# Attention stage of a hybrid decoder step: scores issued ahead of the probability turns over 64 rows, four q/k/v buffers, value tiles loaded from GpSimd's queue

## The chip, the cores and the metric

The kernel runs on one core of a Trainium2 chip, as one launch. The metric is the device time of that launch in microseconds; three runs of the kernel before gave a median of 3432.28 (3430.13 to 3432.78). The engines are TensorE (PE, with its weight loads as PEld), VectorE (DVE), ScalarE (ACT), GpSimd (POOL) and SyncE (SP), which issues most of the DMAs.

## What is computed

One inference step of a decoder trunk with two layers, for a prompt of 1024 tokens and eight sample tokens (1032 columns in all, width 1024, all in float32). Layer 0 is attention in three groups of 8 heads of 64, with window and dilation (128, 1), (512, 4) and (2048, 16), followed by a SwiGLU feed-forward; layer 1 is retention and another SwiGLU. The part that the change touches is the attention of the prompt:

```
for g in range(3):                                 # dilations 1, 4, 16
    s = einsum('nbqhd,nbkhd->nbhqk', q_blocks, k_band)      # blocks of 128 queries, 256 keys
    s = where(0 <= dist <= n_rel and kpos >= 0, s, -inf)
    m = max(s); p = exp(s - m); l = sum(p)
    acc = einsum('nbhqk,nbkhd->nbqhd', p, v_band)
o = combine(acc, m, l over the three groups)       # then the output projection
```

The sample tokens attend to cached keys and values: for each of 8 samples the kernel multiplies 211 cached keys (two tiles of 128 and 83 rows, 512 wide) by the sample's query, sums per head, and goes on from there after the prompt's attention.

## The kernel before

The stages follow one another: a norm, the q/k/v projection (weights in 1 MB units, each issued by GpSimd's DMA queue into one of three slots, split by ScalarE and VectorE into a high and a low half), attention of the prompt with the sample's scores beside it, the combination of the three groups, output projection, feed-forward, retention, feed-forward. The projection leaves q, k and v in DRAM (`qkv_dram`), so that attention can read them back with a stride.

**Attention** has 24 units (`AU`), 8 for each group; a unit is 128 queries of all 8 heads. `AT_PREV` says whether a unit also sees the block of keys before its own: units 1 to 7, and 9, 11, 13, 15; for these the scores are 128 x 256 for each head, for the others 128 x 128. Units 16 to 23 (dilation 16) hold two residues of 64 tokens, loaded in two pieces, with the mask `maskD`. In the text "step a" is what the engines do between the accumulator of unit a-1 and that of unit a: the probabilities and values of unit a, and the turns, scores and masks of unit a+1.

What each engine does in a step, in the order of its own queue:
- TensorE (`at_step`, L905): `turn` of unit a+1 (four transposes of keys into PSUM bank 1, L854, four of queries into bank 0, L862; the queries wait until the accumulator of unit a-1 has left bank 0); `turn_p` 0 and 1 (transposes of the probabilities of two heads each into banks 6 and 7, L886); `scores` of unit a+1 (L874); `turn_p` 2 and 3; `values` (L900) into bank 0. Every float32 matmul of scores and values appears as two records in the trace, a transpose as one.
- VectorE: `keys` (copies of the turned keys, L1152, and of the upper half of the queries, L1154), copy of turn 0, the sample's products (L1187) and sums (L1190) in steps 0 to 7, `masked` (four mask adds from PSUM, L1163), copy of turn 2, `maxima` (one reduction, L1171), copy of the accumulator (L1205).
- ScalarE: `queries` (copy of the lower half, L630), four `exps` of unit a (heads 4 to 7, L637), copies of turns 1 and 3 (L648, L650), four `exps` of unit a+1 (heads 0 to 3).
- SyncE: loads of the queries and keys of unit a+2 once the queries of unit a are turned, of the values of unit a+1 once `values` of the step before is done, store of the accumulator, loads of a sample's keys and queries. There are two buffers in `qkv`, one for each parity.

The queries stand in `aq` as 8 tiles of 128 rows, one for each head; a head occupies 64 rows and the other 64 are zero, set once by a memset. So each score matmul contracts over 128 rows. The units run in loops of two (`AT_RUNS`), with units 0, 7, 14, 15, 22 and 23 written out; in a loop the waits compare semaphores with registers. GpSimd only issues the weight loads here, in one loop over units of weights; its elementwise work (L326, L328) is in the retention stage.

Of the kernel before, what the change touches and what calls it, by code (L numbers as in the profile page):

```python
# [38 lines left out]
P = 128  # L39
# [15 lines left out]
NB = 6  # L55
# [23 lines left out]
AT_RUNS = [(0, 1, 1), (1, 2, 3), (7, 1, 1), (8, 2, 3), (14, 2, 1), (16, 2, 3), (22, 2, 1)]  # L79
# [19 lines left out]
def trunk(nc, x, w, c, kv_cache, state_in, y, kv_p, kv_s, ret_p, ret_s, scratch):  # L99
# [56 lines left out]
    oH = sb("oH", [P, 4, T], F32R, A)  # L156
    oL = sb("oL", [P, 4, T], F32R, A)
# [8 lines left out]
    qkv = sb("qkv", [P, 2, 3, AW], scope=B2)  # L166
    aq = sb("aq", [P, H, P], scope=B2)
# [5 lines left out]
    B2 = ExitStack()  # L173
    cb = sb("cb", [P, CS, G, H, DH + 2], scope=B2)
# [74 lines left out]
    aqk_loaded = [sem(f"aqk_loaded{b}") for b in range(2)]  # L249
    av_loaded = [sem(f"av_loaded{b}") for b in range(2)]  # L250
    q_turned, k_turned, aq_ready, aq_ready2, ak_ready, aq_zeroed = (sem(n) for n in ("q_turned", "k_turned", "aq_ready", "aq_ready2", "ak_ready", "aq_zeroed"))
# [48 lines left out]

    with nc.Block() as block:

        @block.gpsimd
        def _(pool):
# [12 lines left out]
            with pool.Fori(1, first) as r:  # L317
                for s in range(SLOTS):
                    load(r, s)
# [15 lines left out]
        def _(sp):  # L335
# [28 lines left out]
            def pieces(src, a):  # L364


                g, i = a // 8, a % 8
                if g == 0:
                    return [(slice(0, P), src[i * P:(i + 1) * P, :])]
                if g == 1:  # L370
                    return [(slice(0, P), src.rearrange("(l r) n -> r l n", r=4)[i // 2, i % 2 * P:(i % 2 + 1) * P, :])]
                by_residue = src.rearrange("(l r) n -> r l n", r=16)
                return [(slice(q * 64, (q + 1) * 64), by_residue[2 * i + q, :, :]) for q in range(2)]

            def at_load(a, tensors, loaded):
                for s in tensors:
                    for part, src in pieces(qkv_dram[a // 8, s, NS:T, :], a):
                        sp.dma_start(qkv[part, a % 2, s, :], src).then_inc(loaded[a % 2], 16)
# [23 lines left out]
            for a in range(2):  # L402
                at_load(a, (0, 1), aqk_loaded)
                at_load(a, (2,), av_loaded)
# [145 lines left out]
        def _(act):  # L550
# [76 lines left out]
            def queries(f, i):  # L627

                act.wait_ge(q_turned, i * 2 + (f + 1))
                act.activation(aq[0:DH, 0:4, :], ps[0:DH, 0, :].rearrange("p (c t) -> p c t", c=4), ACT.Copy).then_inc(aq_ready, 1)  # L630

            def exps(f, i, half):

                act.wait_ge(m_ready, i * 2 + (f + 1))
                for x in range(half * H // 2, (half + 1) * H // 2):
# [4 lines left out]
            def at_step(a, i):  # L640
                if a + 1 < AU:
                    queries(a + 1, i)
                exps(a, i, 1)
                for q in (1, 3):
                    act.wait_ge(p_turned, i * 8 + (4 * a + q + 1))
                    src = ps[:, 7, :].rearrange("p (x h t) -> p x h t", x=2, h=2)
                    if AT_PREV[a]:
                        act.activation(pt[:, 2 * q:2 * q + 2, :, :], src, ACT.Copy).then_inc(pt_ready2, 1)  # L648
                    else:
                        act.activation(pt[:, 2 * q:2 * q + 2, 1, :], src[:, :, 1, :], ACT.Copy).then_inc(pt_ready2, 1)  # L650
                if a + 1 < AU:
                    exps(a + 1, i, 0)

            act.wait_ge(table_loaded, 32)
            act.wait_ge(aq_zeroed, 1)
            queries(0, 0)
            exps(0, 0, 0)
            for first, n, turns in AT_RUNS:
                if turns == 1:
                    for a in range(first, first + n):  # L660
                        at_step(a, 0)
                else:
                    with act.Fori(0, turns) as i:
                        for a in range(first, first + n):
                            at_step(a, i)
# [111 lines left out]
        def _(pe):  # L777
# [69 lines left out]
            def turn(f, i):  # L847

                k = f % 2
                pe.wait_ge(aqk_loaded[k], i * (32 * AT_PIECES[f]) + 32 * sum(AT_PIECES[k:f + 1:2]))  # L850
                if f:
                    pe.wait_ge(ak_ready, i * 2 + f)
                for p in range(4):
                    mm = pe.transpose(ps[:, 1, p * P:(p + 1) * P], qkv[:, k, 1, p * P:(p + 1) * P], ident[:, :])  # L854
                mm.then_inc(k_turned, 1)
                if f >= 2:
                    pe.wait_ge(acc_ready, i * 2 + (f - 1))
                if f == 1:
                    pe.wait_ge(aq_ready, 1)
                    pe.wait_ge(aq_ready2, 1)  # L860
# [4 lines left out]
            def scores(f, i):  # L865

                pe.wait_ge(aq_ready, i * 2 + (f + 1))
                pe.wait_ge(aq_ready2, i * 2 + (f + 1))
                pe.wait_ge(ak_ready, i * 2 + (f + 1))
                if f:  # L870
                    pe.wait_ge(s_masked, i * 8 + 4 * f)
                for x in range(H):
# [3 lines left out]
                    if x in (3, 7):  # L876
                        mm.then_inc(s_done, 1)

            def turn_p(a, i, q):

                pe.wait_ge(p_ready, i * 16 + (8 * a + 2 * q + 2))
                if a or q >= 2:
                    pe.wait_ge((pt_ready, pt_ready2)[q % 2], i * 4 + (2 * a + q // 2))
                for x in (2 * q, 2 * q + 1):
                    for hf in ((0, 1) if AT_PREV[a] else (1,)):
                        mm = pe.transpose(ps[:, 6 + q % 2, (x % 2) * 256 + hf * P:(x % 2) * 256 + (hf + 1) * P],  # L886
# [3 lines left out]
            def values(a, i):  # L890

                k = a % 2
                halves = (0, 1) if AT_PREV[a] else (1,)
                pe.wait_ge(av_loaded[k], i * (16 * AT_PIECES[a]) + 16 * sum(AT_PIECES[k:a + 1:2]))
                for q in range(4):
                    pe.wait_ge((pt_ready, pt_ready2)[q % 2], i * 4 + (2 * a + q // 2 + 1))
                    for x in (2 * q, 2 * q + 1):
                        hd = 2 * (x % 4) + x // 4
                        for hf in halves:
                            mm = pe.matmul(ps[:, 0, x * DH:(x + 1) * DH], pt[:, x, hf, :],  # L900
                                           qkv[:, (k + 1 + hf) % 2, 2, hd * DH:(hd + 1) * DH],
# [3 lines left out]
            def at_step(a, i):  # L905
                if a + 1 < AU:
                    turn(a + 1, i)
                turn_p(a, i, 0)
                turn_p(a, i, 1)
                if a + 1 < AU:  # L910
                    scores(a + 1, i)
                turn_p(a, i, 2)
                turn_p(a, i, 3)
                values(a, i)

            for b in range(NB):
                pe.wait_ge(drained[b], drain(J_WO - NB + b))
            turn(0, 0)
            scores(0, 0)
            for first, n, turns in AT_RUNS:  # L920
                if turns == 1:
                    for a in range(first, first + n):
                        at_step(a, 0)
                else:
                    with pe.Fori(0, turns) as i:
                        for a in range(first, first + n):
                            at_step(a, i)
# [146 lines left out]
        def _(dve):  # L1074
# [75 lines left out]
            def keys(f, i):  # L1150
                dve.wait_ge(k_turned, i * 2 + (f + 1))
                dve.tensor_copy(ak[:, f % 2, :, :], ps[:, 1, :].rearrange("p (c t) -> p c t", c=4)).then_inc(ak_ready, 1)  # L1152
                dve.wait_ge(q_turned, i * 2 + (f + 1))
                dve.tensor_copy(aq[DH:P, 4:8, :], ps[DH:P, 0, :].rearrange("p (c t) -> p c t", c=4)).then_inc(aq_ready2, 1)  # L1154

            def masked(f, i):
# [3 lines left out]
                for q in range(4):  # L1160
                    if q % 2 == 0:
                        dve.wait_ge(s_done, i * 4 + (2 * f + q // 2 + 1))
# [3 lines left out]
            def maxima(f, i):  # L1166

                k = f % 2
                dve.wait_ge(acc_stored[k], i * (16 * AT_PIECES[f]) + (16 + 16 * sum(AT_PIECES[k:f:2])))
                dve.wait_ge(s_masked, i * 8 + (4 * f + 4))  # L1170
# [403 lines left out]
```

## Time and profile before

| | |
|---|---|
| median of 3 runs | 3432.28 us (3430.13 to 3432.78) |
| span of the profiled execution, which is the only time it has | 3431.7 us |
| granted TensorE clock, mean | 0.981 |
| busy PE / PEld / DVE / ACT / POOL | 3302.9 / 3141.1 / 1647.8 / 878.4 / 112.3 us |
| chain that ended last, by engine | PE 90%, DVE 6%, issue 1%, DMA 1%, ACT 1%, SPq 1% |
| chain, by line | L801 (projections) 79%; L874 2%, L900 1%, L886 1% |
| attention stage, first turn to last accumulator copy | 519.5 to 748.8 us |

Times count from the start of the span. Busy is the time in which an engine executed anything; a matmul record also lasts longer than the distance to the next one, as matmuls are pipelined. A clock of 1.00 in a stretch means that TensorE had its full 2.4 GHz all the time, 0.50 would be 1.2 GHz. In a timeline, consecutive instructions of one line are merged into one row with a count.

### The profile page before, as it was taken

What the parts mean: (1) busy time and instruction counts of PE and PEld (TensorE: products, weight loads), DVE (VectorE), ACT (ScalarE), POOL (GpSimd) and SP (SyncE); (2) the same over time, 40 slices, a digit from 0 to 9 for tenths busy, and PEclk for the clock granted to TensorE, in tenths of its full rate; (3) what the DMA queues carried; (4) which work ended last, traced back from release to release, by engine and by line L of the source; (5) the groups of instructions that cost most, each with busy time, mean ns of one, the idle gap of its engine ahead of it and who ended that gap; (6) DMA issues with size and microseconds to landing.
All of it is one profiled execution on the core that took longest, in us unless ns stands there. A gap on an engine that the chain in (4) does not pass through costs nothing.

```text
span 3431.7 us, 57622 instructions
## 1 busy us (share of the span) xinstructions
PE 3302.9 (96%) x21956; PEld 3141.1 (92%) x21956; DVE 1647.8 (48%) x3356; ACT 878.4 (26%) x2294; POOL 112.3 (3%) x191
## 2 busy tenths in 40 slices
PE   7999998879999999999999999899999999999999
PEld 6999998856999999999999999867787999999999
DVE  7755648765633443344512212077666633443343
ACT  4433434542311111112211121133333311111110
POOL 0000000000000000000000000011111000000000
PEclk9999999988999999999999999999999999999999
DMA  4222225356511111111222222375654111111111
GB/s 148 95 77 92 77 81 175 120 154 256 196 49 37 49 51 47 37 50 61 75 91 83 95 95 83 103 235 191 196 177 135 38 49 37 39 59 49 37 37 49
DMA packets 166095, 326.32 MB, mean 95 GB/s; under 512 B 20209, under 2 KB 99777, under 8 KB 149881
## 3 DMA queue, kind: packets, MB, share of 16 engines
q1 hardware_dynamic: 148232, 195.33, 17.1%
q0 software_dynamic: 17712, 128.98, 10.7%
q8 instruction: 95, 1.56, 0.2%
q14 instruction: 56, 0.45, 0.0%
HBM read 250.28 MB, written 101.76 MB: 103 GB/s over the span
## 4 chain that ended last, share of the span: by engine, by line
PE 90%; DVE 6%; issue 1%; DMA 1%; ACT 1%; SPq 1%; DVEq 0%; ACTq 0%; PEldq 0%
PE ps L801 79%; PE ps L1045 2%; PE ps L1037 2%; PE ps L874 2%; PE ps L1029 1%; PE ps L900 1%; PE ps L1026 1%; DVE un L1095 1%; DVE hL L1086 1%; DVE al L1171 1%; PE ps L886 1%; DVE rt L1089 1%; PE ps L785 0%; PE ps L1012 0%; PE ps L1051 0%
## 5 line engine op out<-in xcount | busy, mean ns | idle before, releaser
L801 PE MATMUL ps<-hH,wH 128*128 128x344 f32 x2880 | 923.3, 321 | 15.7 <-DVE hL L1086 12.0
L801 PE MATMUL ps<-hH,wL 128*128 128x344 f32 x2880 | 921.6, 320 | 0.0
L801 PE MATMUL ps<-hL,wH 128*128 128x344 f32 x2880 | 920.7, 320 | 0.0
L801 PEld LDWEIGHTS ps<-hH,wH 128*128 128x128 f32 x2880 | 543.8, 189 | 18.8 <-issue 16.2
L801 PE MATMUL ps<-wH,hH 128*128 128x256 f32 x1872 | 529.5, 283 | 16.4 <-DVE qn L1136 7.1
L801 PEld LDWEIGHTS ps<-hH,wL 128*128 128x128 f32 x2880 | 543.1, 189 | 0.0
L801 PEld LDWEIGHTS ps<-hL,wH 128*128 128x128 f32 x2880 | 542.2, 188 | 0.0
L801 PE MATMUL ps<-wH,hL 128*128 128x256 f32 x1872 | 528.5, 282 | 0.0
L801 PE MATMUL ps<-wL,hH 128*128 128x256 f32 x1872 | 527.3, 282 | 0.0
L1080 DVE TENSOR_TENSOR wL<-raw,wH 128x2048 fp32r<-128x2048 f32 x123 | 281.3, 2287 | 507.4 <-ACT wH L557 507.4
L557 ACT ACTIVATE wH<-raw 128x2048 fp32r<-128x2048 f32 x123 | 233.1, 1912 | 706.8 <-PE ps L801 702.2
L1318 DVE TENSOR_TENSOR us<-ps,gs 128x344 f32<-128x344 f32 x132 | 68.2, 517 | 708.5 <-PE ps L801 708.5
L801 PEld LDWEIGHTS ps<-wH,hH 128*128 128x128 f32 x1872 | 355.3, 190 | 17.6 <-issue 10.3
L801 PEld LDWEIGHTS ps<-wH,hL 128*128 128x128 f32 x1872 | 355.9, 190 | 0.0
L801 PEld LDWEIGHTS ps<-wL,hH 128*128 128x128 f32 x1872 | 355.0, 190 | 0.0
L801 PE MATMUL ps<-hidH,wL 128*128 128x344 f32 x1056 | 338.9, 321 | 0.0
L801 PE MATMUL ps<-hidL,wH 128*128 128x344 f32 x1056 | 338.6, 321 | 0.0
L801 PE MATMUL ps<-hidH,wH 128*128 128x344 f32 x1056 | 337.3, 319 | 0.0
L1329 DVE TENSOR_TENSOR xT<-ps,xT 128x344 f32<-128x344 f32 x528 | 260.6, 514 | 133.2 <-PE ps L801 132.4
L692 ACT ACTIVATE gs<-ps 128x344 f32<-128x344 f32 x132 | 60.0, 458 | 721.8 <-PE ps L801 721.6
L801 PEld LDWEIGHTS ps<-hidL,wH 128*128 128x128 f32 x1056 | 199.0, 188 | 0.0
L801 PEld LDWEIGHTS ps<-hidH,wH 128*128 128x128 f32 x1056 | 198.3, 188 | 0.0
(167 smaller groups left out, 3882.6 us busy)
## 6 DMA issues: line engine op xcount, KB each, us to landing
raw<-in_w POOLq DMA_DIRECT2D x123, 1024.0 KB, 5.1
qkv_rows<-ot SPq DMA_DIRECT2D x144, 128.0 KB, 1.7
zS<-in_state_in SPq DMA_DIRECT2D x32, 512.0 KB, 4.9
ret_s<-zS SPq DMA_DIRECT2D x32, 512.0 KB, 6.0
kv_s<-in_cache SPq DMA_DIRECT2D x2, 8160.0 KB
qkv<-qkv_rows SPq DMA_DIRECT2D x48, 256.0 KB, 3.6
g_cols<-rw SPq DMA_DIRECT2D x48, 172.0 KB, 1.9
v_rows<-rw SPq DMA_DIRECT2D x64, 128.0 KB, 1.9
```

The source lines that it names most:

```text
L557: act.activation(wH[:, s, :], raw[:, s, :], ACT.Copy).then_inc(hi_ready[s], 1)
L692: act.activation(gs[:, p % 3, :], ps[:, jg % NB, 0:TS], ACT.Silu).then_inc(drained[jg % NB], 1)
L801: mm = pe.matmul(out, lhs[k][a], rhs[k][b], start=(k == 0 and q == 0), stop=(k == n - 1 and q == 2))
L874: mm = pe.matmul(ps[:, 2 + x // 2, (x % 2) * 256 + hf * P:(x % 2) * 256 + (hf + 1) * P], aq[:, x, :], ak[:, (f + 1 + hf) % 2, x % 4, :], s ...
L886: mm = pe.transpose(ps[:, 6 + q % 2, (x % 2) * 256 + hf * P:(x % 2) * 256 + (hf + 1) * P], sc[:, a % 2, x, hf * P:(hf + 1) * P], ident[:, :])
L900: mm = pe.matmul(ps[:, 0, x * DH:(x + 1) * DH], pt[:, x, hf, :], qkv[:, (k + 1 + hf) % 2, 2, hd * DH:(hd + 1) * DH], start=(hf == halves[0 ...
L1026: mm = pe.matmul(out, rv[:, ch % RS, e * P:(e + 1) * P], sT[:, k, :], start=True, stop=(ch == 0))
L1037: mm = pe.matmul(ps[:, 2 + f, :], kd[:, k, f, :], rv[:, ch % RS, :], start=True, stop=True)
L1045: mm = pe.matmul(ps[0:NS, 7, :], zm[:, f, ch, :], zS[:, ch % RS, f, :], start=(ch == 0 and f == 0), stop=(ch == NS - 1 and f == 1))
L1080: tt(wL[:, s, :], raw[:, s, :], wH[:, s, :], ALU.subtract).then_inc(lo_ready[s], 1)
L1318: tt(us[:, p % 2, :], ps[:, ju % NB, 0:TS], gs[:, p % 3, :], ALU.mult).then_inc(drained[ju % NB], 1)
L1329: tt(xT[:, d, tok(t)], ps[:, j % NB, 0:TS], xT[:, d, tok(t)], ALU.add).then_inc(drained[j % NB], 1)
```

## The change

TensorE issues the whole of `turn` and `scores` of unit a+1 first, then the four turns of probabilities, then the values. The queries are copied by ScalarE alone, all 128 rows, into 4 tiles that hold two heads each; a score matmul contracts over the 64 rows of its head (`rows`), and the heads go in the order 0, 4, 1, 5, 2, 6, 3, 7, so that upper and lower rows alternate. Masks and maxima come in two halves in that order, and the probabilities are turned in the order of their pairs 0, 2, 1, 3. ScalarE does four exps of unit a, the queries of unit a+1, two exps, the copy of turn 1, two exps, the copy of turn 3. `qkv` has four buffers; queries and keys of unit a+4 are loaded by SyncE after the accumulator's store, the values of unit a+3 by GpSimd's queue after the values of unit a. GpSimd also takes the sample's products from VectorE; the sums stay there and follow the maxima. All 24 units are written out, without loops. The tensors `oH` and `oL` move to the scope of the combination, which makes room.

```diff
-    qkv = sb("qkv", [P, 2, 3, AW], scope=B2)
-    aq = sb("aq", [P, H, P], scope=B2)
+    qkv = sb("qkv", [P, QS, 3, AW], scope=B2)
+    aq = sb("aq", [P, 4, P], scope=B2)
...
+QS = 4
+HEAD_ORDER = (0, 4, 1, 5, 2, 6, 3, 7)
+TURN_ORDER = (0, 2, 1, 3)
+EXP_ORDER = (0, 1, 4, 5, 2, 3, 6, 7)
...
@@ gpsimd
+            for a in range(QS):
+                v_load(a)
...
+            for a in range(AU - QS + 1):
+                if a < NS:
+                    k = a % 2
+                    pool.wait_ge(b_loaded[k], 16 * 8 * (a // 2 + 1))
+                    for tl, n in ((0, P), (1, 83)):
+                        pool.tensor_tensor(bK[0:n, k, tl, :], bK[0:n, k, tl, :], bQ[0:n, k, tl, :], ALU.mult).then_inc(b_prod, 1)
+                if a >= 1:
+                    pool.wait_ge(pv_done, a + 1)
+                    v_load(a + QS - 1)
+            load(mixing, 2)
...
@@ sync
             for a in range(AU):
-                if a + 2 < AU:
-                    sp.wait_ge(q_turned, a + 1)
-                    at_load(a + 2, (0, 1), aqk_loaded)
-                if 1 <= a < AU - 1:
-                    sp.wait_ge(pv_done, a + 1)
-                    at_load(a + 1, (2,), av_loaded)
                 sp.wait_ge(acc_ready, a + 1)
                 for part, dst in pieces(acc_dram[a // 8], a):
                     sp.dma_start(dst, al[part, a % 2, :, :].rearrange("p h n -> p (h n)")).then_inc(acc_stored[a % 2], 16)
+                if a + QS < AU:
+                    qk_load(a + QS)
...
@@ scalar
+                act.wait_ge(m_ready, 2 * a + 1)
+                exps(a, EXP_ORDER[0:4])
                 if a + 1 < AU:
-                    queries(a + 1, i)
+                    queries(a + 1)
+                act.wait_ge(m_ready, 2 * a + 2)
+                exps(a, EXP_ORDER[4:6])
+                turned_odd(a, 1)
+                exps(a, EXP_ORDER[6:8])
+                turned_odd(a, 3)
...
@@ tensor
+                for n, x in enumerate(HEAD_ORDER):
+                    rows = slice(x // 4 * DH, (x // 4 + 1) * DH)
                     for hf in ((0, 1) if AT_PREV[f] else (1,)):
                         mm = pe.matmul(ps[:, 2 + x // 2, (x % 2) * 256 + hf * P:(x % 2) * 256 + (hf + 1) * P],
-                                       aq[:, x, :], ak[:, (f + 1 + hf) % 2, x % 4, :], start=True, stop=True)
+                                       aq[rows, x % 4, :], ak[rows, (f + 1 + hf) % 2, x % 4, :], start=True, stop=True)
...
+            for a in range(AU):
+                if a + 1 < AU:
+                    turn(a + 1)
+                    scores(a + 1)
+                for n in range(4):
+                    turn_p(a, n)
+                values(a)
...
@@ vector
+            for a in range(AU):
                 if a + 1 < AU:
+                    keys(a + 1)
+                    masked(a + 1, 0)
+                turned_even(a, 0)
+                if a + 1 < AU:
+                    masked(a + 1, 1)
+                turned_even(a, 2)
+                if a + 1 < AU:
+                    maxima(a + 1, 0)
+                    maxima(a + 1, 1)
                 if a < NS:
+                    sample_scores(a)
+                dve.wait_ge(pv_done, a + 1)
```

## Rows read from the trace of the kernel before

**Rows 1.** Stretches: us, PE, PEld, DVE, ACT, POOL busy (x instructions), clock, DMA share, GB/s
```profile
539.20:551.10 11.90, 11.15 (x86) 11.15 (x87) 10.36 (x16) 5.90 (x20) 0.00 (x0) 0.86 0.46 142
551.10:604.60 53.50, 51.59 (x442) 48.57 (x441) 51.22 (x71) 27.95 (x96) 0.00 (x0) 1.00 0.59 180
...
613.90:692.40 78.50, 67.91 (x547) 63.04 (x545) 53.30 (x81) 40.79 (x156) 0.00 (x0) 0.96 0.37 113
692.40:740.80 48.40, 42.45 (x336) 37.74 (x334) 38.23 (x71) 29.07 (x126) 0.00 (x0) 1.00 0.48 143
740.80:748.10 7.30, 5.04 (x24) 4.15 (x24) 1.51 (x4) 3.75 (x18) 0.00 (x0) 0.77 0.24 74
```

**Rows 2.** VectorE's timeline, accumulator copies: start, us, line, out<-in [idle before]
```profile
539.22 0.68 DVE L1205 COPY al<-ps 128x512 f32<-128x512 f32 x1
...
551.08 0.69 DVE L1205 COPY al<-ps 128x512 f32<-128x512 f32 x1 [0.31 <-PE ps L900]
...
604.59 0.69 DVE L1205 COPY al<-ps 128x512 f32<-128x512 f32 x1 [0.25 <-PE ps L900]
...
613.85 0.69 DVE L1205 COPY al<-ps 128x512 f32<-128x512 f32 x1 [0.96 <-PE ps L900]
...
692.37 0.69 DVE L1205 COPY al<-ps 128x512 f32<-128x512 f32 x1 [1.91 <-PE ps L900]
...
740.75 0.69 DVE L1205 COPY al<-ps 128x512 f32<-128x512 f32 x1
...
748.08 0.69 DVE L1205 COPY al<-ps 128x512 f32<-128x512 f32 x1 [3.99 <-PE ps L900]
```

**Rows 3.** TensorE's timeline, one step with previous keys in both units
```profile
562.51 0.66 PE L862 MATMUL ps<-ident,qkv 128*128 128x128 f32 x4 [0.34 <-DVE al L1205]
563.00 1.33 PE L886 MATMUL ps<-ident,sc 128*128 128x128 f32 x8
564.23 3.83 PE L874 MATMUL ps<-ak,aq 128*128 128x128 f32 x32
567.90 1.04 PE L886 MATMUL ps<-ident,sc 128*128 128x128 f32 x8
568.78 3.68 PE L900 MATMUL ps<-qkv,pt 128*128 128x64 f32 x32
```

**Rows 4.** TensorE's timeline, one step without previous keys
```profile
694.70 2.05 PE L874 MATMUL ps<-ak,aq 128*128 128x128 f32 x16 [0.49 <-ACT aq L630]
696.59 0.60 PE L886 MATMUL ps<-ident,sc 128*128 128x128 f32 x4
697.02 2.01 PE L900 MATMUL ps<-qkv,pt 128*128 128x64 f32 x16
```

**Rows 5.** ScalarE's timeline: exp and turn copy with and without previous keys, queries' copy
```profile
562.55 0.49 ACT L637 ACTIVATE sc<-sc,al 128x256 f32<-128x256 f32 x1
...
568.98 0.60 ACT L648 ACTIVATE pt<-ps 128x512 f32<-128x512 f32 x1 [2.43 <-PE ps L886]
...
693.81 0.59 ACT L630 ACTIVATE aq<-ps 64x512 f32<-64x512 f32 x1 [1.66 <-PE ps L862]
694.31 0.39 ACT L637 ACTIVATE sc<-sc,al 128x128 f32<-128x128 f32 x1
...
697.22 0.38 ACT L650 ACTIVATE pt<-ps 128x256 f32<-128x256 f32 x1 [1.01 <-PE ps L886]
```

**Rows 6.** VectorE's timeline, the same step as rows 3: sample's sums, masks, maxima
```profile
565.73 1.27 DVE L1190 TENSOR_REDUCE bS<-bK 128x512 f32 x2
566.92 2.47 DVE L1163 TENSOR_TENSOR sc<-ps,maskP 128x512 f32<-128x512 f32 x4
...
569.91 2.27 DVE L1171 TENSOR_REDUCE al<-sc 128x8 f32<-128x2048 f32 x1
```

**Rows 7.** TensorE's waits, 515 to 760: releaser, us in total, times, longest
```profile
PE ps L854 <- DMA qkv<-qkv_rows: 7.6, 4, 5.9
```

**Rows 8.** GpSimd by line and shape, whole span: count, busy us, mean ns, idle before
```profile
L326 POOL TENSOR_TENSOR rsq<-rsq 128x256 f32<-128x256 f32 x32 | 24.4, 764 | 233.7 <-ACT rsq L749 233.7
```

More of the change, by code:

```diff
@@ L316, in _, with v_load @@
             first = U_RO // SLOTS + 1
-            with pool.Fori(1, first) as r:
+            mixing = U_WO // SLOTS + 1
+            with pool.Fori(1, mixing) as r:
+                for s in range(SLOTS):
+                    load(r, s)
+            load(mixing, 0)
+            load(mixing, 1)
+            def v_load(a):
+                for part, src in pieces(qkv_dram[a // 8, 2, NS:T, :], a):
+                    pool.dma_start(qkv[part, a % QS, 2, :], src).then_inc(av_loaded[a % QS], 16)
+            pool.wait_ge(job_done, J_WO)
+            pool.wait_ge(rope_done, G * 4 * MT)
+            for b in range(NB):
+                pool.wait_ge(stored[b], 16 * ((G - 1) * QKV_J // NB + 1))
+            for a in range(QS):
+                v_load(a)
+            for b in range(NB):
+                pool.wait_ge(stored[b], 16 * (G * QKV_J // NB + 1))
+            for a in range(AU - QS + 1):
[8 more added lines that the diff above has]
+            load(mixing, 2)
+            with pool.Fori(mixing + 1, first) as r:
                 for s in range(SLOTS):
@@ L401, in _ @@
                 sp.wait_ge(stored[b], 16 * ((G - 1) * QKV_J // NB + 1))
[L402 to L404 removed]
+            for a in range(QS):
+                qk_load(a)
             for b in range(NB):
@@ L624, in _, with queries, exps @@
                             act.activation(ot[:, b, :], ps[:, b, 0:HC], ACT.Copy).then_inc(drained[b], 1)
[L627 to L635, printed above, removed]
+            def queries(f):
+                act.wait_ge(q_turned, f + 1)
+                act.activation(aq[:, :, :], ps[:, 0, :].rearrange("p (c t) -> p c t", c=4), ACT.Copy).then_inc(aq_ready, 1)
+            def exps(f, xs):
+                for x in xs:
                     w_ = sc[:, f % 2, x, (0 if AT_PREV[f] else P):2 * P]
@@ L638, in exps, with turned_odd @@
                                    accum_out=al[:, f % 2, x, DH + 1:DH + 2]).then_inc(p_ready, 1)
-            def at_step(a, i):
-                if a + 1 < AU:
-                    queries(a + 1, i)
[L643 to L665, printed above, removed]
+            def turned_odd(a, n):
+                q = TURN_ORDER[n]
+                act.wait_ge(p_turned, 4 * a + n + 1)
+                src = ps[:, 7, :].rearrange("p (x h t) -> p x h t", x=2, h=2)
+                if AT_PREV[a]:
+                    act.activation(pt[:, 2 * q:2 * q + 2, :, :], src, ACT.Copy).then_inc(pt_ready2, 1)
+                else:
+                    act.activation(pt[:, 2 * q:2 * q + 2, 1, :], src[:, :, 1, :], ACT.Copy).then_inc(pt_ready2, 1)
+            act.wait_ge(table_loaded, 32)
+            queries(0)
+            for a in range(AU):
+                act.wait_ge(m_ready, 2 * a + 1)
+                exps(a, EXP_ORDER[0:4])
+                if a + 1 < AU:
+                    queries(a + 1)
[4 more added lines that the diff above has]
+                turned_odd(a, 3)
             act.wait_ge(b_step, 2)
@@ L900, in values @@
                             mm = pe.matmul(ps[:, 0, x * DH:(x + 1) * DH], pt[:, x, hf, :],
-                                           qkv[:, (k + 1 + hf) % 2, 2, hd * DH:(hd + 1) * DH],
+                                           qkv[:, (k - 1 + hf) % QS, 2, hd * DH:(hd + 1) * DH],
                                            start=(hf == halves[0]), stop=(hf == 1))
                 mm.then_inc(pv_done, 1)
[L905 to L914, printed above, removed]
             for b in range(NB):
                 pe.wait_ge(drained[b], drain(J_WO - NB + b))
[L918 to L927, printed above, removed]
+            turn(0)
+            scores(0)
+            for a in range(AU):
[5 more added lines that the diff above has]
+                values(a)
             pe.wait_ge(b_scored, NS)
@@ L1174, in turned_p, with maxima @@
-            def turned_p(a, i, q):
-                dve.wait_ge(p_turned, i * 8 + (4 * a + q + 1))
+            def maxima(f, half):
+                k, w0 = f % 2, 0 if AT_PREV[f] else P
+                if half == 0:
+                    dve.wait_ge(acc_stored[k], 16 + 16 * sum(AT_PIECES[k:f:2]))
+                dve.wait_ge(s_masked, 4 * f + 2 * half + 2)
+                for par in range(2):
+                    x = slice(4 * par + 2 * half, 4 * par + 2 * half + 2)
+                    mx = dve.tensor_reduce(al[:, k, x, DH:DH + 1], sc[:, k, x, w0:2 * P], AX.X, ALU.max, negate=True)
+                mx.then_inc(m_ready, 1)
@@ L1207, in _, with sample_scores @@
-            dve.wait_ge(job_done, J_WO)
-            dve.memset(aq[:, :, :], 0.0).then_inc(aq_zeroed, 1)
-            dve.wait_ge(table_loaded, 32)
-            dve.wait_ge(aq_zeroed, 1)
-            keys(0, 0)
-            masked(0, 0)
-            maxima(0, 0)
-            for first, n, turns in AT_RUNS:
-                if turns == 1:
-                    for a in range(first, first + n):
-                        at_step(a, 0)
-                else:
-                    with dve.Fori(0, turns) as i:
-                        for a in range(first, first + n):
-                            at_step(a, i)
+            def sample_scores(b):
+                for tl, n, done in ((0, P, b_red), (1, 83, b_scored)):
+                    dve.wait_ge(b_prod, 2 * b + tl + 1)
+                    dve.tensor_reduce(bS[0:n, tl, b, :], bK[0:n, b % 2, tl, :].rearrange("p (h d) -> p h d", h=H), AX.X, ALU.add)\
+                        .then_inc(done, 1)
@@ new lines, in _ @@
+            dve.wait_ge(table_loaded, 32)
+            keys(0)
+            for half in range(2):
+                masked(0, half)
+                maxima(0, half)
+            for a in range(AU):
+                if a + 1 < AU:
+                    keys(a + 1)
[4 more added lines that the diff above has]
+                turned_even(a, 2)
+                if a + 1 < AU:
+                    maxima(a + 1, 0)
+                    maxima(a + 1, 1)
+                if a < NS:
+                    sample_scores(a)
+                dve.wait_ge(pv_done, a + 1)
+                dve.tensor_copy(al[:, a % 2, :, 0:DH], ps[:, 0, :].rearrange("p (x d) -> p x d", x=H)).then_inc(acc_ready, 1)
```

122 lines of the change are left out of this document (48 added, 74 removed).

## The prediction

> **What bounds the kernel now.** I read the busy shares first (TensorE 96% of the span, next VectorE 48%), then the chain that ended last. Outside the attention stage both are the big projections, which the diff doesn't touch; so only the 233 us from the first turns of keys (519.5) to the last accumulator copy (748.8) can move, and what follows that copy is the same code. In that stage I read the stretches [rows 1], the step clock that the 24 accumulator copies give [rows 2], and one step instruction by instruction [rows 3 to 6].
>
> In steps 2 to 6 (unit and next unit both with previous keys) TensorE is busy 51.6 of 53.5 us and VectorE 51.2 [rows 1]: both are full, no transfer is late, and five steps take 604.59 - 551.08 = 53.5, or 10.70 each [rows 2]. On TensorE a step is an unbroken train: turn of queries (562.51), turns 0 and 1 of the probabilities (563.00), 32 score records (564.23 to 567.90), turns 2 and 3, 32 value records (568.78 to 572.30) [rows 3]. The first two turns stand between the turn of queries and the scores, and so cover ScalarE's copy of the queries.
>
> Group 1 (steps 8 to 15, units alternately without and with previous keys) takes 692.37 - 613.85 = 78.5 us, 9.8 a step; TensorE is busy 67.9 of 78.5. Group 2 takes 6.9 a step (48.4 over seven), TensorE busy 42.5 of 48.4 [rows 1, 2]. All waits of TensorE for q/k tiles are 7.6 us in four pieces, 5.9 of it the very first load [rows 7]: the two-deep buffers cost at most 1.7 us.
>
> **The change, part by part.** *Order on TensorE.* Turn of queries, scores, four turns of probabilities, values. I follow one step from the end of the values, t = 0, both units with previous keys. VectorE's copy of the accumulator ends and is seen at 0.75 (in group 1's last step 692.37 to about 693.1) [rows 2]; turn of queries 0.66 [rows 3]; now nothing is left to run under the queries' copy, so 0.59 for it [rows 5] and about 0.2 until the scores start (aq ready 694.40 by [rows 5], scores 694.70 in [rows 4], 0.3; 0.2 taken since the waits no longer go through loop registers). With 0.05 for signals the scores start at 2.25. They take 3.67 [rows 3] if they run as now: 5.92. Turns 0 and 1, 0.88 (567.90 to 568.78), and 0.2 until the last has landed and is seen: 7.00. Then ScalarE's queue decides: it holds copy of turn 1, exps of heads 6 and 7, copy of turn 3, in that order, and the first waits for turn 1, which now stands behind the scores. Copy 0.60, two exps 2 x 0.49 [rows 5]: 8.60. Turn 3 (0.06 + 0.44): 9.10. Values 3.52 + 0.17 until they have landed: 12.8. By the same rows the old step comes out at 0.75 + 0.49 + 1.23 + 3.67 + 0.88 + 3.52 + 0.2 = 10.74, against the measured 10.70, so the method holds. VectorE in the new step: eight 0.6 us items (keys, masks, two copies, accumulator), maxima about 2.3, sample sums 1.2: 8.3 of 12.8, not the bound [rows 6].
>
> Neither with previous keys (group 2): 2.25 + scores 1.89 + two turns 0.43 + 0.2 + copy 0.38 + two exps 0.77 + 0.06 + 0.22 + values 2.01 = 8.2 [rows 4, 5]. With, next without: scores 1.89 in the first sum, 11.0. Without, next with: TensorE's sum is 10.0, but VectorE still has to finish the second masks and 2.3 us of maxima before the accumulator copy; from the first turn's landing (6.35) that is 0.33 + 1.2 + 0.33 + 2.3 = 10.5 [rows 6]. A pair of group 1: 21.5.
>
> Sum against [rows 2]: step 1 and the five after it 6 x 12.8 - 65.4 = +11.4; step 7 11.0 - 9.3 = +1.7; group 1 4 x 21.5 - 78.5 = +7.5; group 2 7 x 8.2 - 48.4 = +9.0. The last step shrinks: before, 16 exps and sums in a row stand ahead of its turns (7.33 us in all, the granted clock 0.77 [rows 1]); now half the exps are done a step earlier: 0.43 + 0.2 + 0.38 + 0.77 + 0.06 + 0.22 + 2.01, and 0.3 in which ScalarE is still at the middle exps, = 4.4, so -2.9 (zero if the clock falls further). The first step I take as unchanged: its maxima come by halves, but its turns now wait behind 32 scores; -2.5 to +1. Together +26.7.
>
> *Scores over 64 rows, heads alternating between the upper and lower rows.* No row of before shows two matmuls on separate row halves at once. Bounds: nothing gained (3.67 and 1.89), or exactly half (1.83 and 0.95); a loss is possible too if switching from 128 to 64 rows and back drains the array, at most the 0.17 by which a record outlasts the next one's start, twice a step. I take nothing gained: all single-row trains here, transposes, scores and values alike, advance at about 0.11 us a record whatever their width (64 or 128 columns) [rows 3], which looks like the weight load and not the moving rows.
> The page TensorEngine Tiling (Array Packing) of the Trainium skill, Key Properties, says that different tiles can execute weight loads and matmuls in parallel, and that a change of tiling mode drains TensorE. By the first sentence the scores would shrink as in rivals 1 and 2 below; no run here shows either yet.
>
> *Half copy of queries off VectorE, products of the sample keys to GpSimd.* About 0.6 and 1.2 us a step off VectorE, whose 8.3 are hidden. GpSimd's only elementwise row is 0.76 us for 128x256 [rows 8]; a product has twice that, so 0.8 to 1.5 each, two a step, done by t = 4 and needed at t = 11: hidden. Before a slow product could hold the accumulator copy it would have to cost five times the row.
>
> *Four buffers, value tiles on GpSimd's queue, loops unrolled.* Loads run three steps ahead: SyncE's four q/k pieces and two stores now follow the accumulator copy, the value loads wait behind GpSimd's products and the values of the step before; neither is needed for 20 us. Gain: the 1.7 us, already gone in group 2's 8.2. GpSimd's next weight load (slot 2) is issued after the stage, as its slot only comes free then anyway. Unrolling takes the register waits away (0.1 a step, used above) and adds instruction loads, taken as nothing; steps 14 and 15, unrolled already, ran like their neighbours.
>
> So 3431.7 (span of the profiled execution, 0.6 below the median) + 26.7 + 0.6 = 3459.
>
> **Rivals.**
> 1. The halves overlap where the stream passes from one half to the other. The stream is head 0 (two key halves, two records each), head 4, head 1: four records on one half, then four on the other, in order, so one of four is hidden: 3.67 to 2.75, and 1.89 to 0.95 where there are two and two. Steps 11.9, 10.05, 9.6 and 7.3: +5.9, +0.8, +0.1, +2.5, -2.9 = +6.4, so 3438. For it: the heads are alternated and write different banks. Against: the 0.11 us floor above.
> 2. The halves overlap fully, scores at half everywhere. Steps 10.95, 10.05, 8.7, 7.3: +0.3, +0.8, -3.5, +2.5, -2.9, first step -1.5: -4.3, so 3428, not slower. It decides from about 45% off the score time on; the queries' copy and the exps behind turn 1 stay in the way, so even this is within 0.2%, barely.
> 3. TensorE's clock falls in the new gaps (0.8 before the scores, about 1.3 before turn 3). Before, the step at 539 ran at 0.86 and took 11.9 instead of 10.7 [rows 1, 2]: 1.2 a step. In every one of 22 steps that is +26 on top: 3485. Against: group 1 has gaps of that size and kept 0.96.
> 4. The buffers were the point and the order costs nothing: at most 1.7 us, 3431. The rows leave no room for that, as the queries' copy loses its cover in any case.
>
> **How the numbers follow.** Forecast 0.50, rival 1 0.30, rival 2 0.11, rival 3 0.07, rival 4 0.02. The range takes in rival 1 and a few clock falls (some ten at 1.2 us): 3433 to 3473; the forecast's own range is 3450 to 3473. A difference under 0.2% (6.9 us) can't be told from no change. Faster: a third of rival 2 and of 4, and what I have overlooked, 0.07. Same: the rest of them and half of rival 1, 0.22. Slower: 0.71.
>
> **What would show it.** Accumulator copies 12.8 apart in group 0, 21.5 a pair in group 1 and 8.2 in group 2; ahead of the scores an idle of 0.7 to 0.8 ended by ScalarE's copy of queries, ahead of turn 3 about 1 us ended by ScalarE's exps; VectorE no longer busy 96% in steps 2 to 6; no wait for q/k tiles after the first. I am wrong if the 32 score records take well under 3.7 us, if turn 3 doesn't wait for ScalarE, or if the last wait of a step is a product or a value tile.

## The result and the profile after

The changed kernel takes 3440.42 us (median of 11 runs, 3435.07 to 3443.06) against 3432.18 before (11 runs): a ratio of 1.0020, 95% interval 1.0012 to 1.0027. So it is slower, as forecast, but by 8.2 us and not by 26.7. The profiled execution has a span of 3439.8.

First the stretches of the kernel after, with the columns of [rows 1], from accumulator copy to accumulator copy: step 1, steps 2 to 7, group 1, and group 2 with the last step.

```profile
541.74:555.13 13.39, 11.65 (x90) 10.28 (x89) 8.71 (x15) 5.82 (x19) 0.00 (x0) 0.77 0.39 125
555.13:621.40 66.27, 53.34 (x514) 47.27 (x513) 49.66 (x84) 34.39 (x114) 18.48 (x18) 1.00 0.52 162
621.40:700.55 79.15, 60.84 (x546) 52.04 (x545) 48.70 (x96) 40.98 (x152) 5.33 (x10) 0.96 0.36 113
700.55:756.25 55.70, 41.02 (x360) 33.12 (x358) 35.09 (x87) 33.29 (x143) 6.19 (x12) 1.00 0.39 115
```

In steps 2 to 7 TensorE is busy 53.34 of 66.27 us, where it was full before [rows 1]: the new order has opened gaps on it. VectorE is no longer full either (49.66).

The accumulator copies again give the step clock (VectorE's timeline, columns of [rows 2]).

```profile
541.74 0.69 DVE L1222 COPY al<-ps 128x512 f32<-128x512 f32 x1 [0.16 <-PE ps L925]
...
555.13 0.69 DVE L1222 COPY al<-ps 128x512 f32<-128x512 f32 x1 [0.24 <-PE ps L925]
...
566.34 0.69 DVE L1222 COPY al<-ps 128x512 f32<-128x512 f32 x1 [0.24 <-PE ps L925]
...
611.18 0.69 DVE L1222 COPY al<-ps 128x512 f32<-128x512 f32 x1 [0.24 <-PE ps L925]
...
621.40 0.69 DVE L1222 COPY al<-ps 128x512 f32<-128x512 f32 x1 [1.59 <-PE ps L925]
...
700.55 0.69 DVE L1222 COPY al<-ps 128x512 f32<-128x512 f32 x1 [3.15 <-PE ps L925]
...
752.00 0.69 DVE L1222 COPY al<-ps 128x512 f32<-128x512 f32 x1 [0.88 <-PE ps L925]
...
756.25 0.69 DVE L1222 COPY al<-ps 128x512 f32<-128x512 f32 x1 [2.21 <-PE ps L925]
```

The table takes the stage apart by these copies; e1, e5, e2 and e8 are runs of the next section. "Projection to first turn" runs from the start of ScalarE's last copy of the projection (513.61 before, 514.80 after) to the first turn of keys.

| us | before | after | e1 | e5 | e2 | e8 |
|---|---|---|---|---|---|---|
| projection to first turn | 5.85 | 8.90 | 9.39 | 5.79 | 8.98 | 8.52 |
| first turn to first copy | 19.76 | 18.04 | 19.02 | 16.13 | 15.38 | 15.52 |
| step 1 | 11.86 | 13.39 | 14.32 | 10.92 | 12.29 | 11.44 |
| steps 2 to 6 | 53.51 | 56.05 | 64.30 | 50.90 | 52.02 | 46.31 |
| step 7 | 9.26 | 10.22 | 11.07 | 9.45 | 8.80 | 8.80 |
| group 1 | 78.52 | 79.15 | 89.95 | 71.33 | 69.43 | 69.46 |
| group 2, seven steps | 48.38 | 51.45 | 57.43 | 45.97 | 43.99 | 45.54 |
| last step | 7.33 | 4.25 | 4.50 | 7.18 | 6.28 | 4.34 |
| sum | 234.47 | 241.45 | 269.98 | 217.67 | 217.17 | 209.93 |

After minus before is 241.45 - 234.47 = 7.0. The rest of the 8.1 between the two profiled spans is the projection, which ended 1.2 later in this execution; the ten profiled executions of this study have that end anywhere from 511.68 to 515.93 under the same projection code, so no step of the change is behind it.

Then one step between units with previous keys, as [rows 3], and the scores of one without, as [rows 4] (TensorE's timeline of the kernel after).

```profile
557.28 2.16 PE L896 MATMUL ps<-ak,aq 64*128 64x128 f32 x32 [0.69 <-ACT aq L658]
559.37 1.09 PE L909 MATMUL ps<-ident,sc 128*128 128x128 f32 x8
560.90 0.63 PE L909 MATMUL ps<-ident,sc 128*128 128x128 f32 x4 [0.44 <-DVE pt L1192]
562.12 0.66 PE L909 MATMUL ps<-ident,sc 128*128 128x128 f32 x4 [0.60 <-ACT sc L664]
562.62 3.68 PE L925 MATMUL ps<-qkv,pt 128*128 128x64 f32 x32
566.14 0.61 PE L877 MATMUL ps<-ident,qkv 128*128 128x128 f32 x4
567.18 0.63 PE L884 MATMUL ps<-ident,qkv 128*128 128x128 f32 x4 [0.43 <-DVE al L1222]
...
710.05 1.16 PE L896 MATMUL ps<-ak,aq 64*128 64x128 f32 x16 [0.69 <-ACT aq L658]
711.14 0.66 PE L909 MATMUL ps<-ident,sc 128*128 128x128 f32 x4
```

The gaps stand where the forecast put them: 0.69 ahead of the scores for ScalarE's copy of the queries, 0.60 ahead of turn 3 for its exps. But 32 score records take 2.09 us until the next train (a run of records of one line) starts (557.28 to 559.37), not 3.67, and 16 take 1.09, not 1.89.

Last TensorE's waits over the stage (515 to 760, columns of [rows 7]).

```profile
PE ps L896 <- ACT aq L658: 17.0, 24, 1.1
PE ps L909 <- ACT sc L664: 12.1, 23, 1.0
PE ps L884 <- DVE al L1222: 11.5, 21, 1.0
PE ps L877 <- DMA qkv<-qkv_rows: 8.9, 1, 8.9
```

Each of the first three stands in almost every step: the price of the order. The fourth is the very first load, 8.9 where it was 5.9 [rows 7].

### The profile page after: what moved, and what is told of

Same layout as the page of the kernel before. It is cut to its first block, busy times and chain, and to the rows that moved or that the text cites. A ratio compares the mean times of both kernels' runs of the same rounds, so it can differ in the third digit from the quotient of the medians.

```text
span 3439.8 us, 57258 instructions
## 1 busy us (share of the span) xinstructions
PE 3279.9 (95%) x21956; PEld 3110.6 (90%) x21956; DVE 1623.8 (47%) x3387; ACT 882.5 (26%) x2294; POOL 149.6 (4%) x239
## 3 DMA queue, kind: packets, MB, share of 16 engines
q8 instruction: 101, 1.65, 0.2%
## 4 chain that ended last, share of the span: by engine, by line
PE 90%; DVE 5%; ACT 2%; issue 1%; DMA 1%; SPq 1%; ACTq 0%; PEldq 0%; DVEq 0%
PE ps L824 79%; PE ps L1058 2%; PE ps L1050 2%; PE ps L925 2%; PE ps L1042 1%; PE ps L896 1%; PE ps L1039 1%; DVE un L1108 1%; PE ps L909 1%; DVE hL L1099 1%; ACT sc L664 1%; DVE rt L1102 1%; DVE al L1222 0%; PE ps L884 0%; ACT aq L658 0%
```

## Experiments

**e1, the scores over 128 rows again, in the new order** (zero-padded queries; the upper ones copied by VectorE, as before).

```diff
-                                       aq[rows, x % 4, :], ak[rows, (f + 1 + hf) % 2, x % 4, :], start=True, stop=True)
+                                       aq[:, x, :], ak[:, (f + 1 + hf) % 2, x % 4, :], start=True, stop=True)
...
```

> The changed kernel with one part undone: the score matmuls again contract over 128 rows, half of them zeros, with the upper half of the queries copied by VectorE as before; order, buffers and queues stay changed. Theory A (the order costs what the forecast said, and two row halves working at once pay most of it back): 32 score records advance at about 0.115 us each instead of 0.065, accumulator copies 12.8 apart in steps 2 to 6 (11.2 in the changed kernel), 21.5 a pair in group 1 (19.2), 8.2 in group 2 (7.35), time about 3466. Rival B (the scores became faster for another reason, such as the new place in the order or the loops written out): the 32 records stay near 2.1 us and the time near 3440.

3469.71 us, ratio to before 1.0106 (1.0089 to 1.0123), 29 us slower than the change: theory A. TensorE's timeline of e1:

```profile
609.46 3.81 PE L897 MATMUL ps<-ak,aq 128*128 128x128 f32 x32 [0.83 <-DVE aq L1168]
...
622.32 2.02 PE L897 MATMUL ps<-ak,aq 128*128 128x128 f32 x16 [0.83 <-DVE aq L1168]
```

Against the rows after (2.16, 1.16) the records cost 1.65 and 0.86 more, and the steps grow by the same: 64.30 - 56.05 = 5 x 1.65 in steps 2 to 6, 57.43 - 51.45 = 7 x 0.85 in group 2. This kernel meets the sums of the forecast: 12.86 a step (12.8), 11.07 in step 7 (11.0), 21.68 in the first pairs of group 1 (21.5), 8.20 in group 2 (8.2), 4.50 in the last (4.4). Step 1 (14.32) and two steps of group 1 (12.71 and 12.67 instead of 11.07) are longer, at granted clocks of 0.88, 0.87 and 0.87.

**e2, the old order of TensorE and VectorE, everything else as in the change.**

```diff
-                    scores(a + 1)
-                for n in range(4):
-                    turn_p(a, n)
+                turn_p(a, 0)
+                turn_p(a, 1)
+                if a + 1 < AU:
+                    scores(a + 1)
+                turn_p(a, 2)
+                turn_p(a, 3)
...
```

> The changed kernel with TensorE's and VectorE's order put back: turns 0 and 1 of the probabilities before the scores, the copy of turn 0 before the masks; row halves, four buffers, queues, GpSimd's products all stay. Theory A: the queries' copy and the exps behind turn 1 are hidden again; steps 2 to 6 then end on VectorE (masks, maxima and sample sums in a row after the scores) at about 10.1, pairs of group 1 at 16.6, group 2 at 6.3; time about 3412. Rival B (the order costs little, and the 8 us come from the start of the stage, the clock and the 64-row form): steps stay at 11.2, 19.2 a pair and 7.35, time 3437 to 3443.

3417.64 us, ratio 0.9954 (0.9938 to 0.9971): theory A in kind, with steps 2 to 5 at 10.11 (10.1 said) and group 2 at 6.2 (6.3), but pairs of 17.36 (16.6) and a total 5.6 above its 3412. The order of TensorE and VectorE costs 23 us, and with the old one the change beats the kernel before. TensorE's timeline of e2, one step:

```profile
570.66 0.63 PE L884 MATMUL ps<-ident,qkv 128*128 128x128 f32 x4 [1.54 <-DVE al L1225]
571.13 1.04 PE L909 MATMUL ps<-ident,sc 128*128 128x128 f32 x8
572.10 2.16 PE L896 MATMUL ps<-ak,aq 64*128 64x128 f32 x32
```

The waits ahead of the scores and of turn 3 are gone. What holds its step at 10.1 is the 1.54 for the accumulator's copy, which stands behind VectorE's sums of the sample.

**e3, GpSimd waits for the first queries and keys before its first value tiles.**

```diff
+            pool.wait_ge(aqk_loaded[0], 32)
             for a in range(QS):
                 v_load(a)
```

> The changed kernel with one wait more: GpSimd issues the first four value tiles only when the first queries and keys have landed. Theory A (the value tiles, 1 MB, are issued 2 us ahead of the first queries and keys and share the DMA engines with them): first turn of keys about 3 us earlier relative to SyncE's first q/k issue (3 us after it instead of 6.6), time about 3437. Rival C (the eight q/k loads that SyncE now issues in a row hold each other up): first turn still 6 us after the issue, time 3440.

3436.45 us (1.0008, 0.9998 to 1.0017), 4 below the change: theory A. Three chains of waits show the start of the stage, the kernel before first, then the change, then e3 (start, us, what).

```profile
515.86 0.33 SPq L378
...
516.24 3.08 DMA qkv<-qkv_rows
...
519.46 1.09 PE ps L854 x4
```

```profile
517.07 0.33 SPq L411
...
517.45 6.11 DMA qkv<-qkv_rows
...
523.70 1.09 PE ps L877 x4
```

```profile
513.94 0.33 SPq L412
...
514.31 3.00 DMA qkv<-qkv_rows
...
517.45 1.09 PE ps L878 x4
```

The same 256 KB land in 3.08, 6.11 and 3.00 us. In the change GpSimd issues four value tiles (1 MB) from 515.06 on, 2 us ahead of SyncE's first queries; with the value tiles behind these, the 3 us are back, though SyncE still issues its eight loads in a row. So the value tiles on a queue of their own cost 3 us here, once.

**e4, heads in the order 0, 1, 4, 5, 2, 3, 6, 7.**

```diff
-HEAD_ORDER = (0, 4, 1, 5, 2, 6, 3, 7)
+HEAD_ORDER = (0, 1, 4, 5, 2, 3, 6, 7)
```

> The changed kernel with the heads in the order 0, 1, 4, 5, 2, 3, 6, 7: runs twice as long on one row half before the other half is used (8 records where there are previous keys, 4 where there are none). Theory A1 (the two halves are separate streams, and a half that is free takes its next record from behind those that wait for the other): scores stay at 2.1 us for 32 records, time 3440. Rival A2 (records start in the order of the program, so only the change from one half to the other overlaps): 32 records take 3.2 us or more, steps 2 to 6 about 12.3 apart, time about 3455.

3459.20 us (two runs; ratio 1.0075, 1.0055 to 1.0095). Now eight records follow each other on one half (four without previous keys), where the change has four (two). TensorE's timeline, and then step 1 from copy to copy, columns of [rows 1]:

```profile
589.98 2.82 PE L896 MATMUL ps<-ak,aq 64*128 64x128 f32 x32 [0.69 <-ACT aq L658]
...
625.60 1.26 PE L896 MATMUL ps<-ak,aq 64*128 64x128 f32 x16 [0.69 <-ACT aq L658]
```

```profile
542.50:561.67 19.17, 17.89 (x90) 16.12 (x89) 8.80 (x14) 5.70 (x19) 0.00 (x0) 0.50 0.27 87
```

The 2.82 us lie between the two theories (2.1; 3.2 or more). 0.66 and 0.10 more than after make 11 x 0.66 + 13 x 0.10 = 8.6 of the 19 lost. Most of the rest is in steps 1 and 2: 19.17 and 14.29 us instead of 13.39 and 11.21, step 1 at a granted clock of 0.50, the lower of the two levels (1.2 GHz), and step 2 at 0.76.

**e7, heads in natural order**, all on the upper rows, then all on the lower; masks, maxima, exps and turns follow.

```diff
-HEAD_ORDER = (0, 4, 1, 5, 2, 6, 3, 7)
+HEAD_ORDER = (0, 1, 2, 3, 4, 5, 6, 7)
...
```

> The changed kernel with the heads in natural order 0 to 7: all scores on the upper 64 rows first, then all on the lower ones (masks, maxima, exps and turns in the order that this gives), so the two row halves no longer alternate. Nothing is left out. Theory A (two halves run beside each other only where the program alternates between them in short runs): 32 records of scores take 3.4 to 3.8 us, near the 3.8 of 128 rows, steps 2 to 6 12.4 to 12.9 us, the second group 8.0 to 8.2 a step, total 3460 to 3470 us. Rival B (a matmul over 64 rows is cheaper by itself, whatever stands next to it): 2.1 to 2.2 us, steps 11.2, total 3440 us; the run with blocks of four (2.82 us) speaks against it.

TensorE's timeline, and then stretches of the stage, columns of [rows 1]:

```profile
612.53 3.50 PE L896 MATMUL ps<-ak,aq 64*128 64x128 f32 x32 [0.69 <-ACT aq L658]
...
637.64 1.71 PE L896 MATMUL ps<-ak,aq 64*128 64x128 f32 x16 [0.69 <-ACT aq L658]
```

```profile
625.00:650.00 25.00, 20.59 (x175) 18.57 (x177) 15.19 (x28) 11.91 (x43) 4.95 (x6) 1.00 0.46 135
650.00:675.00 25.00, 21.92 (x125) 18.95 (x123) 12.39 (x24) 9.18 (x34) 1.07 (x2) 0.66 0.21 69
...
700.00:725.00 25.00, 23.13 (x105) 20.37 (x105) 10.03 (x21) 8.88 (x33) 0.54 (x1) 0.50 0.15 43
```

The records' time is theory A's: 64 rows without alternation cost nearly what 128 cost (3.50, 3.81), and where the clock was 1.00 steps took 12.55 us and group 2 7.89 a step, near theory A's. The total went well past both theories: four runs took 3474.84 to 3534.16 us, at mean granted clocks of 0.977 down to 0.953 (the three shorter ones give the ratio 1.0193, 1.0109 to 1.0277). In the profiled execution the clock falls twice in the middle of the stage, at 650 and at 698. Ahead of the first fall TensorE was busy 20.59 of 25 us, 82%, no less than the change in group 1 (60.84 of 79.15, 77%, at 0.96), so idle time is not what sets the two apart. That long runs on one half lower it is suggested by e4 and e7; no run isolates it, and it stays open.

**e5, the kernel before with the row halves alone.**

```diff
-                                       aq[:, x, :], ak[:, (f + 1 + hf) % 2, x % 4, :], start=True, stop=True)
+                                       aq[rows, x % 4, :], ak[rows, (f + 1 + hf) % 2, x % 4, :], start=True, stop=True)
...
```

> The kernel before with one part of the change alone: the scores in two row halves of 64 partitions, taken in turn (0, 4, 1, 5, 2, 6, 3, 7), ScalarE copying all the queries, the masks in the order that this gives. Order of work, two buffers and the SyncE queue for all loads stay as before; nothing is left out. Theory A (the cheap scores are the whole gain, and the buffers and the GpSimd queue bring nothing): scores of 32 records 2.1 to 2.2 us, steps 2 to 6 held by VectorE at 9.4 to 10.1 us (10.7 before), the pairs of the first group 17 to 18 us a pair (19.6), the second group 6.2 to 6.9 a step (6.9), total 3416 to 3422 us, the same as the run with the change's loads and the old order (3417.6). Rival B (the cheap scores pay only together with four buffers and value tiles on GpSimd's queue, since faster steps run into the loads of two buffers): waits for the loads of queries and keys appear on TensorE in the first and second group, total 3425 to 3433 us.

3419.49 us, ratio 0.9962 (0.9948 to 0.9976): theory A; nearly all of e2's gain without buffers or queue. Not all of it need be the scores: VectorE also loses its copy of the upper queries (0.6 us a step), and in steps 2 to 6, where VectorE is still the fuller engine (47.36 of 50.90 us), the gain of 2.6 us is no more than five such copies. In groups 1 and 2, which gain 9.6, VectorE is not full. But B has a grain of truth. TensorE's waits in e5:

```profile
PE ps L854 <- DMA qkv<-qkv_rows: 11.0, 8, 5.8
```

Behind the first there are seven waits of 5.2 us in all (before: three of 1.7, [rows 7]); e2, with four buffers, has none, and by the table it is 1.9 faster in group 1 and 2.0 in group 2. e2's start is 3.2 slower, and its steps 2 to 6 are 1.1 slower (the sums ahead of the accumulator's copy). These cancel to within 2 us.

**e6, e2 with the sums behind the copy of turn 0 and the value tiles as in e3.**

```diff
+                if a < NS:
+                    sample_scores(a)
                 if a + 1 < AU:
                     masked(a + 1, 0)
...
-                if a < NS:
-                    sample_scores(a)
                 dve.wait_ge(pv_done, a + 1)
```

> The change with the old order of scores and masks, and two more edits: VectorE's sums of the samples' products stand behind its copy of turn 0 instead of ahead of the accumulator's copy, and GpSimd waits for the first queries and keys before it issues its first value tiles. Nothing is left out. Theory: the copy of the accumulator no longer waits behind the sums (1.2 us a step; TensorE waited 1.5 us a step for it), so steps 2 to 6 take 9.0 to 9.3 us instead of 10.1; the first turn of the keys comes 5.8 us after the last copy of the projection instead of 9.0; the rest as in the run with the old order (17.4 a pair, 6.2 a step). Total 3406 to 3411 us. Rival: the sums only move the wait (they stand ahead of the masks then, and the scores' banks come free 1.2 us later), steps stay at 10.1, and only the start gains: 3414 us.

3416.52 us, neither of the two. Steps 2 to 6 fell to 47.33, but TensorE's timeline in step 0 has

```profile
531.75 1.00 PE L926 MATMUL ps<-qkv,pt 128*128 128x64 f32 x8
541.73 1.97 PE L926 MATMUL ps<-qkv,pt 128*128 128x64 f32 x8 [8.97 <-DVE pt L1198]
```

and VectorE's

```profile
537.05 0.69 DVE L1204 TENSOR_REDUCE bS<-bK 128x8 f32<-128x512 f32 x1 [7.72 <-POOL bK L357]
```

The first sample's loads are among the last of the burst; with the sums early in VectorE's queue, everything behind them waits for GpSimd's product, and the stretch from the first turn to the first copy takes 22.57 us (e2: 15.38). Group 1 took 74.78 instead of 69.43, at a granted clock of 0.86 (e2: 1.00), in a profiled execution that is the longest of four (3412.22 to 3419.51).

**e8, the sums early in steps 1 to 7 only**, on e2.

```diff
+                if 1 <= a < 8:
+                    sample_scores(a)
                 if a + 1 < AU:
                     masked(a + 1, 0)
...
-                if a < NS:
+                if a < NS and not 1 <= a < 8:
```

> The change with the old order of scores and masks, and VectorE's sums of the samples' products behind its copy of turn 0 in steps 1 to 7 alone; the first step, where the samples' products come late, keeps the sums at its end, and GpSimd issues its value tiles as in the change. Nothing is left out. Theory A (the run before lost its 9 us in step 0 to VectorE standing in front of the late products, and gained in steps 2 to 6): no wait of TensorE for turn 0's copy in step 0, first step 15.4 us as in the run with the old order, steps 2 to 6 9.2 to 9.4 us instead of 10.1, group 2 and pairs as there, total 3411 to 3414 us. Rival B (the early sums cost elsewhere what they give, by products that are late in every step): 3416 to 3418 us, as the run with the old order.

3412.54 us, ratio 0.9937 (0.9920 to 0.9954), theory A, the lowest ratio here, though its interval overlaps e2's. VectorE's timeline has its steps of 9.2 to 9.4:

```profile
551.41 0.69 DVE L1227 COPY al<-ps 128x512 f32<-128x512 f32 x1 [0.17 <-PE ps L925]
...
560.80 0.67 DVE L1227 COPY al<-ps 128x512 f32<-128x512 f32 x1
...
569.97 0.67 DVE L1227 COPY al<-ps 128x512 f32<-128x512 f32 x1
```

## Why the prediction had the sign and missed the size

**Where it failed.** The step is "I take nothing gained" for the scores over 64 rows, argued from the floor of 0.11 us a record: the term of 3.67 and 1.89 us measured 2.1 and 1.1. The prediction named this as what would make it wrong (32 score records in well under 3.7 us). The floor was real (e1 3.81 for 32, e7 3.50 on halves one after the other), but it is the floor of one stream. Alternating, two streams run: single records of the change start in pairs 4 to 14 ns apart, with about 110 ns from pair to pair, where those of e1 start one by one, 111 to 112 ns apart. So one microsecond of scores holds 19 records in the change and 12 in e1 (stretches of the score line alone: us, PE and PEld busy (x instructions), clock, DMA share, GB/s).

```profile
557.40:558.40 1.00, 1.00 (x19) 1.00 (x21) 1.00 0.69 265
...
559.00:560.00 1.00, 1.00 (x12) 1.00 (x11) 1.00 1.07 408
```

That e7 (halves, not alternating) keeps 3.50 of e1's 3.81 shows that the alternation makes the gain and not the 64 rows; by e4 the gain shrinks with the length of the runs on one half. At a clock of 1.00, the single records of a train of 32 tell how much a change of half hides: e7, with one change, has three pairs, e4, with three, nine, and the change, with seven, fifteen pairs, nearly all that 32 records can make. So a change of half hides up to three records here, not the one that rival 1 gave it. The Trainium skill, TensorEngine Tiling (Array Packing), Key Properties, has tiles that load weights and multiply in parallel: the 2.1 us agree with it, and the rows before could not have spoken on it. What can show here of its drain at a change of mode is small: from the start of the last score record to that of the next record, a turn, it is 202 to 203 ns in the change and 111 to 112 in e1, so 0.09 us, within the bound of 0.17 that the prediction gave.

With 2.1 and 1.1 in place of the two terms, the forecast's own sums give 11.2 a step (measured 11.21), 10.2 in step 7 (10.22), 7.4 in group 2 (7.35) and 19.1 for a pair of group 1 (19.15, where the clock didn't fall).

**New order.** Right. Idle ahead of the scores 0.69 (0.7 to 0.8 said), and with the scores at full price (e1) the steps at a clock of 1.00 are within 0.2. One wait was left out: turn 2 waits 0.44 for VectorE's copy of turn 0, whose bank it writes; it lies within the time ScalarE needs anyway, and leaves 0.60 of the wait of about 1 said for turn 3. By e2 against the change the order costs 23 us; with 128 rows, e1 against before, 37, of which 3.5 are the start.

**The sign is in part luck.** With these terms the forecast's own sum is 6 x 11.2 - 65.4 + 0.9 + 4 x 19.1 - 78.5 + 7 x 7.4 - 48.4 - 2.9 = +1 us or so in place of +26.7, which is no change: the halves give back nearly all that the order costs. The 8.2 measured rest on terms that the forecast had at nothing, above all 3.05 at the start and 2.2 and 2.5 that go with the clock, all below. With the start alone mended, e3 can't be told from before (1.0008, 0.9998 to 1.0017).

**Last step** -3.08 (said -2.9), **first step** -1.72 (said 0, between -2.5 and +1).

**GpSimd's products** take 1275 ns (0.8 to 1.5 said) and are hidden in the change: no wait of VectorE for them stands among its waits in the stage. The row of GpSimd by line, 515 to 760, columns of [rows 8], is below. In e6, where the sums stand early, their lateness made TensorE wait 9 us at once.

```profile
L356 POOL TENSOR_TENSOR bK<-bK,bQ 128x512 f32<-128x512 f32 (+1 forms) x16 | 20.0, 1275 | 14.9 <-DMA bQ<-qkv_rows 14.7
```

**Value tiles on GpSimd's queue** were taken as harmless: wrong by 3.05 us, at the first load, which I had looked at only in the steady steps. **Four buffers**, at most 1.7: no run has them alone. In faster steps two buffers cost 5.2 us of waits (e5), and e2 is 3.9 faster than e5 in groups 1 and 2, where the loops and ScalarE's order differ too.

**The clock.** Step 1 of the change ran at 0.77 where before's ran at 0.86 [rows 1], and took 13.39 instead of 11.21: 2.2 us. In group 1 two steps took 11.24 and 11.68 instead of 10.20, 2.5 us, at 0.85 in both; before's group 1 had a mean of 0.96 as well [rows 1]. That these 2.2 and 2.5 are the clock's is argued from such stretches (e1's long steps are like them); no run changes it alone. In the profiled executions it first rose to 1.00 in this stage at 526 in before, 529 in e3, 548 in the change, 569 in e4 and 578 in e7; what sets these apart is open. Rival 3's fall in every step did not come; steps 2 to 7 ran at 1.00 with all their gaps.

**The rivals.** Rival 1's 3438 is nearest to the time, but for another reason: it hid one record of four (2.75 us), where 2.09 was measured, and had nothing for the start and the clock, so its nearness is luck. Rival 2 had the mechanism (steps of 10.95, 10.05 and 7.3 against 11.21, 10.22 and 7.35 us) and said that it decides from 45% off the scores on; the score time fell by 43% (2.09 of 3.67). Between its 3428 and 3440 lie the start (3.05), the projection's end (1.2), step 1's clock (2.2), the two long steps of group 1 (2.5), and about 3 us from steps with scores of previous keys, each some 0.25 longer. Rival 4 fell: by e2 the order does cost, 23 us.

## What to carry to other kernels

A floor read from trains of one kind says nothing about two trains side by side: where the old trace cannot show an overlap, give it a chance by the steps that it would shorten, and price both ends. Halves of the array are worth alternating in short runs (here four records on a half still paired, eight no longer did throughout), and a cheaper operation should first be tried in the order that hides its neighbours: here the halves, with the queries' copy that goes with them, gained 14 us in the old order, and the new order spent more than that. Put a consumer of late loads (the sums in e6, the first queries behind a megabyte of values) where its lateness holds up nothing.

## What the runs showed of the hardware

- Score records over 64 rows, 32 in a train at a granted clock of 1.00: 2.16 us in runs of four records on each half, 2.82 in runs of eight, 3.50 in runs of sixteen; over 128 rows 3.81. A change of half hid up to three records.
- From the start of the last score record over 64 rows to that of the next record, over 128, it is 202 to 203 ns at a clock of 1.00 (the change); from 128 rows to 128 (e1) 111 to 112.
- The stage's first 256 KB load landed in 3.0 to 3.1 us with the value tiles behind it, and in 6.1 with 1 MB of them issued from 2 us ahead on another engine's queue.
- In e7 TensorE's granted clock fell from 1.00 (625 to 650, busy 82%) to 0.50, 1.2 GHz, at 650, was back at 1.00 from 667 to 698, and stood at 0.50 again from 700 to 725, busy 23.13 of 25 us; why is open.
